# S5 and the first gate blocks placed between the attention's slots, with keys and values in chunks of 1024

**Trace summary.** One profiled execution on the slowest core, in us unless ns is written; L12 is line 12 of the kernel. 1 busy time (PEld: TensorE's weight loads), 2 busy tenths in 40 slices (PEclk: granted clock), 3 DMA queues, 4 the chain that ended last, 5 costly groups with the idle time before them and its releaser, 6 DMA issues. The chain is left out here.

```text
span 2938.9 us, 48041 instructions; the slowest of 8 cores (2902.4 to 2938.9 us)
## 1 busy us (share of the span) xinstructions
PE 2219.4 (76%) x17458; PEld 1102.8 (38%) x17458; DVE 894.9 (30%) x1482; ACT 1456.5 (50%) x1814; POOL 390.1 (13%) x298
## 2 busy tenths in 40 slices
PE   4530288998871444899999999999981799999997
PEld 4410144444430121544445544444440344444443
DVE  4976433323320777100000000000000244444443
ACT  0022433333310111899997899999990232232322
POOL 0630001100000222000000000000000423332221
PEclk9855599999985665899995799999995899999998
DMA  8335434433245443443332223332309312222210
GB/s 170 94 119 171 174 113 126 147 109 116 87 96 116 140 135 117 127 111 105 97 88 72 72 83 100 88 96 77 102 2 202 106 65 80 79 79 79 79 52 35
DMA packets 131281, 301.65 MB, mean 103 GB/s; under 512 B 15288, under 2 KB 73432, under 8 KB 125032
## 3 DMA queue, kind: packets, MB, share of 16 engines
q1 hardware_dynamic: 108208, 239.18, 27.1%
q0 software_dynamic: 18240, 42.62, 6.6%
q10 hardware_dynamic: 4608, 16.78, 1.6%
HBM read 227.06 MB, written 85.20 MB: 106 GB/s over the span
## 5 line engine op out<-in xcount | busy, mean ns | idle before, releaser
L1294 ACT ACTIVATE a_pT<-a_S 128x1024 bf16<-128x1024 f32 x1056 | 979.9, 1375 | 49.4 <-PE a_S L1235 35.5
L1235 PE MATMUL a_S<-a_Q,a_K 70*128 70x512 bf16 (+3 forms) x2304 | 684.1, 383 | 12.6 <-DMA a_V<-V_d 12.5
L1272 PEld LDWEIGHTS a_O<-a_V,a_pT 128*128 128x128 bf16 x8448 | 359.8, 101 | 517.1 <-issue 506.9
L1272 PE MATMUL a_O<-a_V,a_pT 128*128 128x65 bf16 x8448 | 451.1, 198 | 68.8 <-ACT a_pT L1294 5.2
L1302 DVE RECIPROCAL a_rec<-a_O 128x4 f32<-128x4 f32 x64 | 11.7, 182 | 970.3 <-PE a_O L1272 970.3
L1550 ACT ACTIVATE z_th<-z_pf 128x512 bf16<-128x512 f32 x128 | 74.2, 598 | 244.6 <-PE z_pf L1481 213.4
L1235 PEld LDWEIGHTS a_S<-a_Q,a_K 70*128 70x128 bf16 x2304 | 161.3, 102 | 21.8 <-issue 15.8
L709 PE MATMUL p_ptr<-id_b,p_hn 128*128 128x128 bf16 x512 | 43.2, 234 | 162.6 <-DVE p_hn L861 159.2
L744 PE MATMUL p_pf<-p_hT,wk 128*128 128x512 bf16 x512 | 138.1, 431 | 15.9 <-DVE p_hT L875 15.9
L1556 POOL DMA_DIRECT2D z_wza<-w_in x1 | 0.9, 926 | 1043.1 <-POOLq L139 1043.1
L1481 PE MATMUL z_pf<-z_hT,z_wga 128*128 128x512 bf16 x512 | 125.8, 390 | 10.7 <-ACT z_th L1536 10.7
(11 more groups left out here) (244 smaller groups left out, 2757.2 us busy)
## 6 DMA issues: line engine op xcount, KB each, us to landing
p_x<-x SPq DMA_DIRECT2D x16, 2048.0 KB, 8.0
z_x<-x SPq DMA_DIRECT2D x32, 512.0 KB, 5.7
out<-z_x ACTq DMA_DIRECT2D x32, 512.0 KB, 3.2
w<-w_ada SPq DMA_DIRECT2D x12, 1024.0 KB, 5.1
M_d<-s_M SPq DMA_DIRECT2D x8, 1280.0 KB, 5.1
q_M<-M_d SPq DMA_DIRECT2D x32, 320.0 KB, 3.1
a_K<-K_d SPq DMA_DIRECT2D x8, 1120.0 KB
V_d<-p_V POOLq DMA_DIRECT2D x16, 520.0 KB, 4.9
```

Of the source, the lines that this page charges most:

```text
L1235: mm = pe.matmul(S[a % 3][:, c0:c0 + nq * 128], lhsT=k_t[:, kt * 128:(kt + 1) * 128], rhs=q_t[:, i0 * 128:(i0 + nq) * 128], start=(j == 0) ...
L1272: mm = pe.matmul(o3[:, i0 + t, :], lhsT=pT[a % 4][:, c0:c0 + 128], rhs=Vb[u % NKV][:, kt, :], start=new, stop=ends)
L1294: act.activation(out=pT[a % 4][:], in_=S[a % 3][:], func=AF.Exp).then_inc(s_exp, 1)
```

**Old kernel.**

| what | value |
|---|---|
| time, median of 3 runs | 2921.56 us (2919.38 to 2926.05) |
| the profiled execution, its own time | 2940.2 us |
| its span (slowest of 8 cores) | 2938.9 us (2902.4 to 2938.9) |
| PE busy, share of the span | 2219.4 us, 76% |
| ACT busy | 1456.5 us, 50% |
| DVE busy | 894.9 us, 30% |
| POOL busy | 390.1 us, 13% |

**Computes.**

```python
h = rmsnorm(x, g_norm) * (1 + scale) + shift          # scale, shift, gate from c @ w_ada
q, k, v, f_logit, z_a, u, z_b, g_a, g_b = split(h @ w_in)
y_a = forgetting_attention(q, k, v, log_sigmoid(f_logit + b_f)) * silu(z_a)   # causal, 8 heads of 64
y_b = gelu(s5_ssm(u, ...))                            # 32 groups of 16 channels, 64 complex states each
y_b = y_b * sigmoid(y_b @ w_glu + b_glu) * silu(z_b)
merged = sigmoid(g_a) * (y_a @ w_up_a) + sigmoid(g_b) * (y_b @ w_up_b)
out = rmsnorm(x + gate * (merged @ w_out), g_final)   # x: (4, 8192, 1024)
```

**Modification.**

`s5`, `attn` and `phase3` become one stage, `stage2`, without barriers inside. A planner (`plan`) lays the matmuls of S5, of the transposes and of the gate blocks (all called dense) into the attention's slots at a rate of 0.22 to 0.24 us of dense matmuls per slot; what is left runs behind the last slot. The list starts with all 32 groups of S5 and goes on with blocks 0, 1, ... in order. Two PSUM banks serve the dense work during attention, the scores have two buffers in place of three, and the outputs come one slot later. All loads other than Q, K, V are issued by GpSimd: the matrices of S5 group g once the outputs of group g-2 are done, the weights of the gates at groups 4, 8 and 12. K and V come in chunks of 1024 keys, four deep. The sum before the scan, the square and cubic of the GELU and the elementwise work that GpSimd did in `phase3` are on VectorE; ScalarE keeps the tanh. y goes to device memory in another layout.

```diff
-    K.y_d = dscr("y_d", [32, 8, 16, 2, 256], BF16)
+    K.y_d = dscr("y_d", [8, 512, 512], BF16)
...
-        s5(K)
-        nc.all_engine_barrier()
-        attn(K)
-        nc.all_engine_barrier()
-        phase3(K)
+        stage2(K)
...
+def plan():
...
+    order = [("S", 0), ("W", 0)]
+    for g in range(32):
+        if g + 1 < 32:
+            order += [("S", g + 1), ("W", g + 1)]
+        order.append(("Y", g))
+    for b in range(NCH + 1):
+        if b < NCH:
+            order += [("za", b, fc) for fc in range(4)]
+        if b >= 1:
+            order += [("o", b - 1, t, fh) for t in range(4) for fh in range(2)]
+        if b < NCH:
+            for fc in range(4):
+                order += [("glu", b, fc), ("zb", b, fc)]
+            for fc in range(9):
+                if fc < 8:
+                    order += [("ga", b, fc), ("gb", b, fc)]
+                if fc > 0:
+                    order += [("ua", b, fc - 1), ("ub", b, fc - 1)]
+    size = {"S": (2, 0.22), "W": (2, 0.22), "Y": (7, 0.11), "T": (8, 0.06), "glu": (4, 0.22), "ua": (4, 0.22), "ub": (4, 0.22)}
...
+    def rate(s):
+        return (0.22 if s < 250 else 0.24) if s <= W.NSLOT else 0.95
...
+        if kind == "Y":
+            ready = max(ready, due["x", key[1]] + 3)
+        elif kind == "glu" and key[2] == 0:
+            ready = max(ready, due["nat", key[1]] + 2)
+        elif kind == "ua" and key[2] == 0:
+            ready = max(ready, due["zbe", key[1]])
+        elif kind == "o" and key[2:] == (0, 0):
+            ready = max(ready, due["mg", key[1]])
+        if ready > slot:
+            slot, credit = ready, 0.0
+        count, cost = size.get(kind, (8, 0.22))
+        for i in range(count):
+            while credit < cost:
+                slot += 1
+                credit = min(credit + rate(slot), 1.2)
+            credit -= cost
+            while len(n_mm) <= slot:
+                n_mm.append(0)
+            n_mm[slot] += 1
...
+def stage2(K):
...
+    NKV = 4
...
+        Kc = [sb(f"a_K{i}", [KR, 1024], BF16) for i in range(NKV)]
+        Vc = [sb(f"a_V{i}", [128, 8, 65], BF16) for i in range(NKV)]
+        Qb = [sb(f"a_Q{i}", [KR, 512], BF16) for i in range(3)]
+        pT = [sb(f"a_pT{i}", [128, 1024], BF16) for i in range(3)]
...
+        h1 = hTb[1][:].rearrange("p k n -> p (k n)")
+        U = [h1[:, i * 1024:(i + 1) * 1024].rearrange("p (d n) -> p d n", d=2) for i in range(2)]
+        tb = [h1[:, 2048 + i * 1024:2048 + (i + 1) * 1024].rearrange("p (c n) -> p c n", c=2) for i in range(2)]
+        m1 = merged[:].rearrange("p k n -> p (k n)")
+        M = [m1[:, i * 1280:(i + 1) * 1280].rearrange("p (m q) -> p m q", m=10) for i in range(2)]
+        X = [m1[:, 2560 + i * 512:2560 + (i + 1) * 512].rearrange("p (w n) -> p w n", w=2) for i in range(2)]
+        t1, t2 = xj[0][:, 0:512], xj[0][:, 512:1024]
+        Z, th5 = xj[1][:, 0:512], xj[1][:, 512:1024]
+        xs = [xj[2][:, 0:512], xj[3][:, 0:512]]
+        x2 = [xj[2][:, 512:1024], xj[3][:, 512:1024]]
+        S = [ps(f"a_S{i}", [128, 1024]) for i in range(2)]
+        O = [ps(f"a_O{i}", [128, 512]) for i in range(2)]
+        PD = [ps(f"z_pf{i}", [128, 512]) for i in range(2)]
+        banks = [PD[0][:], PD[1][:], S[0][:, 0:512], S[0][:, 512:1024], S[1][:, 0:512], S[1][:, 512:1024], O[0][:], O[1][:]]
...
+            for i, (g, h, c) in enumerate(chunks):
+                u = g * 8 + h
+                if c == 0:
+                    if u >= 3:
+                        sp.wait_ge(s_pv, last[u - 3] + 1)
+                    sp.dma_start(out=Qb[u % 3][:], in_=K.Q_d[h, :, g * 512:(g + 1) * 512]).then_inc(s_q[u % 3], 16)
+                if i >= NKV:
+                    sp.wait_ge(s_pv, chunk_last[i - NKV] + 1)
+                sp.dma_start(out=Kc[i % NKV][:], in_=K.K_d[h, :, c * 1024:(c + 1) * 1024]).then_inc(s_kv[i % NKV], 16)
+                sp.dma_start(out=Vc[i % NKV][:], in_=K.V_d[h, :, 8 * c:8 * c + 8, :]).then_inc(s_kv[i % NKV], 16)
...
+            def s5_in(g):
+                if g >= 2:
+                    pool.wait_ge(s_pf, pf["Y", g - 2])
+                    pool.wait_ge(s_dve, dn["x", g - 2])
+                pool.dma_start(out=M[g % 2], in_=K.M_d[g]).then_inc(s_M[g % 2], 16)
+                pool.dma_start(out=U[g % 2], in_=K.U_d[g].rearrange("(d i) c n -> (i c) d n", d=2)).then_inc(s_M[g % 2], 16)
+                pool.dma_start(out=tb[g % 2], in_=K.tab_d[g]).then_inc(s_M[g % 2], 16)
...
+            for g in range(2, 34):
+                if g < 32:
+                    s5_in(g)
+                if g == 4:
+                    pool.dma_start(out=hTb[0][:], in_=K.hT_d[0]).then_inc(s_h[0], 16)
+                    weight(wza, K.w_in[:, C_ZA:C_ZA + 512], s_wz)
+                    weight(wzb, K.w_in[:, C_ZB:C_ZB + 512], s_wz)
+                    weight(wgl, K.w_glu, s_wz)
+                if g == 8:
+                    weight(wga, K.w_in[:, C_GA:C_GA + 1024], s_wg)
+                    weight(wgb, K.w_in[:, C_GB:C_GB + 1024], s_wg)
+                if g == 12:
+                    weight(wua, K.w_up_a, s_wu)
+                    weight(wub, K.w_up_b, s_wu)
+                    pool.dma_start(out=wo[:], in_=K.wo_d).then_inc(s_wo, 16)
+                pool.wait_ge(s_dve, dn["yo", g - 2])
+                pool.dma_start(out=K.y_d[:, (g - 2) * 16:(g - 1) * 16, :], in_=yo[g % 2][:]).then_inc(s_y5[g % 2], 16)
+            for i in range(2):
+                pool.wait_ge(s_y5[i], 16 * 16)
+            yb_in(0)
...
+            def scores(a):
+                if a >= 2:
+                    pe.wait_ge(s_exp, a - 1)
...
+                    if kind in ("S", "W"):
+                        g = key[1]
+                        w = 0 if kind == "S" else 1
+                        pe.wait_ge(s_M[g % 2], 48 * (g // 2 + 1))
+                        for d in range(2):
+                            u_n = U[g % 2][:, d, :].rearrange("p (o t n) -> p t o n", o=2, n=8)
+                            mm = pe.matmul(p, lhsT=M[g % 2][:, 2 * w + d, :], rhs=u_n, start=(d == 0), stop=(d == 1))
+                            if d == 1:
+                                mm.then_inc(s_pf, 1)
...
+            work = dense()
+            scores(0)
+            for a in range(W.end_slot):
+                if a + 1 < NSLOT:
+                    scores(a + 1)
+                if 1 <= a <= NSLOT:
+                    outputs(a - 1)
+                for _ in range(W.n_mm[a] if a < len(W.n_mm) else 0):
+                    next(work)
+            for _ in work:
+                pass
...
+            act.wait_ge(s_bgl, 1)
+            for a in range(W.end_slot + 1):
+                if a < NSLOT:
+                    act.wait_ge(s_qk, a + 1)
+                    if a >= 3:
+                        act.wait_ge(s_pv, 2 * (a - 2))
+                    act.activation(out=pT[a % 3][:], in_=S[a % 2][:], func=AF.Exp).then_inc(s_exp, 1)
+                for key in W.act_at[a]:
+                    step(key).then_inc(s_act, 1)
...
+            def s5_arg(g):
+                dve.wait_ge(s_pf, pf["Y", g])
+                x_, q_ = xs[g % 2], x2[g % 2]
+                settled(0)
+                v.inc(dve.tensor_copy(out=x_, in_=banks[W.bank["Y", g]]))
+                settled(0)
+                v.inc(dve.tensor_tensor(out=q_, in0=x_, in1=x_, op=ALU.mult))
+                settled(0)
+                v.inc(dve.tensor_scalar(out=q_, in0=q_, scalar1=0.044715, scalar2=1.0, op0=ALU.mult, op1=ALU.add))
+                settled(0)
+                v.inc(dve.tensor_tensor(out=q_, in0=q_, in1=x_, op=ALU.mult))
...
```

More of the change, by code:

```diff
@@ L968, in proj @@
         dve_prog()
[L971 to L1115, removed]
-                if g < 32:
-                    scan(g)
-                if 0 <= g - 1 < 32:
-                    arg(g - 1)
-                if 0 <= g - 2 < 32:
-                    out(g - 2)
-        sp_prog()
-        pe_prog()
-        act_prog()
-        pool_prog()
-        dve_prog()
@@ L1143, in attn_tiles @@
     return tiles
-def attn(K):
+DVE_OPS = {"h": 2, "T": 1, "t1": 1, "t2": 1, "x": 4, "arg": 4, "yo": 1, "nat": 4, "za": 2, "zb": 3, "ua": 1, "ub": 2, "o": 1, "fin": 5}
+def plan():
+    W = Ctx()
+    tiles = attn_tiles()
+    W.tiles = tiles
+    W.NSLOT = len(tiles) // 2
+    W.first = [next(i for i, t in enumerate(tiles) if t[0] * 8 + t[1] == u) for u in range(64)]
+    W.last = [W.first[u + 1] - 1 if u + 1 < 64 else len(tiles) - 1 for u in range(64)]
+    order = [("S", 0), ("W", 0)]
[17 more added lines that the diff above has]
+    size = {"S": (2, 0.22), "W": (2, 0.22), "Y": (7, 0.11), "T": (8, 0.06), "glu": (4, 0.22), "ua": (4, 0.22), "ub": (4, 0.22)}
+    dve, act = [], []
+    for u in range(64):
+        dve.append((W.last[u] // 2 + 1, 0, ("h", u // 8, u % 8)))
+    turned = [(W.last[8 * g + 7] // 2 + 3, [("T", g, 0), ("T", g, 1)]) for g in range(NCH)]
+    due = {}
+    W.units, W.bank, W.start, W.end = [], {}, {}, {}
+    W.before = {}
+    W.mm_at = []
+    slot, credit = 4, 0.0
```

(324 more changed lines are left out.)

587 lines of the change are left out of this document (175 added, 412 removed).

**Effect.** New time over old: 0.9693, so faster.

The kernel with the change takes 2830.33 us (median of 4 runs, 2828.09 to 2833.66) against 2920.47 us for the kernel before on the same chip: ratio 0.9693, 95% interval 0.967 to 0.9716, so 3.1% faster. The forecast was 2,785 us with a range of 2,610 to 2,915 us. Three runs further down (one of the kernel before, one with four input buffers, one with the later store) fell into a slower state, in which the cores of a die show a lower granted clock: the medians count them, which adds 1 to 2 us, and the ratios leave them out.

The account below looks back on a forecast made before the run. TensorE was to bound the slots behind S5, with late loads stalling those before. 950 us until the stage, 505, 903, 430 of blocks and a 15 tail gave 2,803, less 18: 2,785 us, range 2,610 to 2,915.

Parts of the forecast that it names:

- what moves off the end: Behind attention: 90 us of loading and about 2.5 gate blocks (200 us) go, leaving 5.5 blocks (430 us) and a 15 us tail.
- S5 in the slots: First 250 slots: late inputs cost about 6 us per group on 8 us of work, 450 us, 505 us with weights.
- kernel without load stalls: Whole kernel: with no stalls on loads, the time would be near 2,570 us.
- the clock: S5 in attention's slots: load stalls could let TensorE's granted clock fall, so a group takes 20 us; about 3,030 us.
- strongest way to a slower kernel: Stalls in S5's slots lower TensorE's granted clock, a group takes 20 us, remaining work slows too: about 3,030 us; slower 0.16.
- the weights: S5 part: weights loaded in the same queue as the group matrices add about 55 us.
- the slots behind S5: 806 attention slots after S5: TensorE becomes the bound at 0.85 + 0.24 = 1.09 us, 1.12 with losses, about 903 us.

**Why the prediction was right, and where its terms were off.**

The main cause of the measured gain is that 319 us of work behind attention disappeared from the end: 88 us in which the kernel waited for weights and y, and 195 us of gate blocks (2.7 of the 8), which now run between attention's slots; the other 36 us, found by difference, go with blocks that run closer together (72.9 us each, 79.8 before). 214 us of that came back earlier: 113 us because S5's inputs are requested too late and stop attention with it, and 101 us because the slots behind S5 are longer. With the gate blocks alone put behind the last slot the kernel took 2987.1 us, 1.9% slower than before in place of 3.1% faster; with the late requests alone removed (four input buffers in place of two, for which the output weights are loaded later) it took 2599.7 us, 11.4% faster.

- **Right: what moves off the end.** The forecast took 2.5 blocks and 90 us of loading away and left 430 us of blocks and a tail of 15. Measured: 417 us in all, 2.7 blocks moved (195 us), the loading gone.
- **Right in kind, too small in size: S5 in the slots.** The forecast said that S5's inputs come late, because a group's matrices are asked for only when the group two before is done and attention stands in the same TensorE stream. It gave each of the 32 groups 6 us of waiting on 8 us of work and added 55 us for weights in the same queue: some 247 us of waiting and 256 us of work. Measured: 602 us, 18.8 us a group. The waiting in sum was as forecast, 244.7 us in 30 pieces of 8.2 us; the term that was too small is the work, 357 us or 11.2 us a group. At least 50 us of these 101 us too many are the lower clock, since the same matmuls were busy 336 us there and 286 us with early requests; the rest was not taken apart. The sum of the waiting was right by luck: the weights cost less than forecast, and an order that the forecast had not seen cost more. GpSimd stores y of an earlier group ahead of the request, and the store waits for VectorE; with the store issued one group later the wait fell by 51 us and the kernel took 2777.9 us. For a kernel without load stalls the forecast said about 2,570 us; with four input buffers it was 2599.7 us.
- **Named only as a danger, and real in part: the clock.** The forecast's strongest way to a slower kernel, about 3,030 us, was that the stalls pull the granted clock down until a group takes 20 us and the later work is slowed too. A group took 18.8 us; the later work was not slowed (0.99 in the slots behind S5 and in the blocks). After each wait (cores 1 and 7) TensorE ran 3 to 7 us at the lower level: in the stretch shown the granted clock was 0.50, then 0.99. The Trainium skill, TensorE: Matmul & The Clock Gate, section HAM oscillation, describes this pattern, a transfer wait in each round after which the next piece of work starts at the lower clock; this trace agrees (0.50 in the 6 us after the wait).
- **Too large: the weights.** The forecast charged 55 us for weights in the same queue. In the chain of waits three transfers of a group's table stand out with 12.9, 19.7 and 10.65 us, where those between and after them take 3.8 to 6.3: about 28 us more than three of those.
- **Wrong in kind, near in size: the slots behind S5.** The forecast made TensorE their bound by adding 0.24 us of gate work to the 0.85 us that it was busy per slot, 1.12 us with losses. ScalarE stayed the bound, with TensorE close behind: in 100 undisturbed us ScalarE was busy 97.9 us (94.6 with exponentials, the rest with the gates' tanh) and TensorE 96.1 us, and TensorE waited longer for ScalarE (3.7 us) than ScalarE for TensorE (0.9 us). The gate work cost 0.05 us a slot there (0.97 to 1.02 us), of which 0.03 us is the tanh (3.35 us in 98 slots). Its 0.24 us of matmuls made TensorE only 0.14 us busier per slot (0.84 to 0.98 us), so the sum of busy times was too high. Over all 790 slots, with the disturbed borders between blocks, it cost 60 us, 0.08 us a slot. Another 0.06 us a slot came with no gate work in the slots (0.91 to 0.97 us): the merged stage has two score buffers in place of three, and scores then wait for the exponential, but it was not shown that this is the reason. The mean slot is 1.07 us, and the 1.12 was close for the wrong reason.

The errors of size offset each other: 97 us too little for the S5 part, 58 us too much for the slots behind it (845 in place of 903 us), 28 us too much for the end (417 in place of 445 us). That the time came out only 45 us above the forecast is in part luck.

Not settled: which part of the 0.06 us is the third score buffer, the fourth buffer of exponentials or the outputs that come one slot later. These were not tried one by one. Nor was it tried what makes the blocks run closer together, or what each of the other parts of the change (the chunks of K and V, the work moved from GpSimd to VectorE) is worth alone.

**What to carry to other kernels.**

When two jobs are laid into one in-order stream, a late input of the small job stops the large one too. The inputs of the small job therefore need a long lead, and a request should not stand behind a store that waits for another engine. Here S5 had a lead of three groups as a stage of its own and two in the slots; with four the wait fell from 244.7 to 18.4 us (three was not tried in the slots). Two buffers in place of four cost this kernel 230 us, more than twice the 90 us that the whole change brought. And work put beside a saturated engine is priced by a run with and without it, not by adding busy times: 0.24 us of matmuls cost 0.05 us in undisturbed slots and 0.08 us on average, where ScalarE set the pace.
